# Moving the residual split of the weights from VectorE to GpSimd in a two-layer hybrid trunk

## The chip, the cores and the metric

The kernel runs on one core of a Trainium2 chip. The metric is the device time of one execution in microseconds (us). Each of the compared versions is run several times, and medians are compared.

## The reference

The reference is a decoder trunk of two layers on a sequence of 512 positions with 1024 channels, all in float32. Each layer does this:

```
h = RMSNorm(x)
[qA kA vA | qR kR vR gR | gateA gateB] = h @ w_in        # 9728 columns
A: windowed softmax attention, 3 groups (window, dilation) = (128,1), (512,4), (2048,16), 8 heads of 64,
   rotary on the first quarter of each head; the groups are weighted by their softmax denominators
B: retention, 4 heads, key 128, value 256, rotary on the whole key, RMS norm per head, silu(gR) on the output
x = x + (sigmoid(gateA) * (A @ w_a) + sigmoid(gateB) * (B @ w_b)) @ w_o
x = x + relu(RMSNorm(x) @ w_up)^2 @ w_down               # 4096 hidden columns
```

A final RMSNorm ends it. Nearly all of the work is in products of activations with weights.

## The kernel before

**Three products for one.** A float32 product is made of three products in the format fp32r, which keeps fewer bits: each operand is split into `hi`, the value rounded to fp32r, and `lo`, the rest. TensorE adds `w_hi*h_hi + w_hi*h_lo + w_lo*h_hi` in PSUM (`three`, lines 1075 to 1077). The activations are split once for each stage. The weights are split as they stream in, and this split is what the change touches.

**Units.** All weights come in units of 128 partitions x 2048 columns (1 MB), 82 for each layer, numbered through by `n`. A unit passes through four engines. SyncE loads it into `raw[s]` (`load`; s is the unit's number modulo 2) when the split of the unit before last is done. ScalarE rounds it to `w_hi[s]` in two halves of 1024 columns (`hi_halves`, line 393), when it has landed and the unit before last has been consumed by TensorE. The difference `w_lo[s] = raw[s] - w_hi[s]` is made in two halves too: this is `lo(n, s)`, line 683, on VectorE. TensorE waits for `lo_done`, half by half (`weights`), and does 48 matmuls of 512 columns for the unit, into two PSUM banks `pj[0]` and `pj[1]` one after the other; `w_a` has half-sized units.

**Order of the stages in a layer** (each engine has its own program with its own loops, and meets the others by semaphores alone):

- values, 6 units: `vA`.
- pairs, a loop over 4 head pairs with 6 units each. Units 0 to 2 are queries and keys of the three attention groups, unit 3 those of retention, unit 4 the retention values, unit 5 the retention gate. Each of the units 0 to 3 gives two tiles (u, o) that are rotated, in this order: ScalarE copies the bank to `rot` (line 465; only when the tile before has been written, `rot_out`), VectorE shuffles it to `swp` (766) and multiplies it by the sines (768), GpSimd multiplies `rot` by the cosines into `rcos` (663), VectorE adds the two into `qk` (773, 775 with a strided layout) or `qkR` (779). `rot`, `swp` and `rcos` have one buffer each. While TensorE goes through units 3 to 5 it does, between half tiles, the scores, transpositions and values of the attention (`scores`, `turn`, `values`) and the retention (`st`, `ret`). The first `scores` comes half a unit behind the end of unit 2 and needs all six rotated tiles of units 0 to 2. VectorE adds masks (790), decays (812), and at the end of a pair normalises and gates the retention (856 to 864).
- gates, 4 times 4 units: two gates, `w_b`, `w_a`. `gate` scales, ScalarE makes the sigmoid, `merge(p)` multiplies (926), adds (932), and splits the result into `m_hi` (940) and `m_lo` (942). The output projection reads these, k by k.
- output projection, 4 units: `x_add` (978), and the norm and split of the new `x` in `scale_and_split` (690 to 699).
- MLP, 4 times 8 units: 4 of `w_up` with `relu_square` (992 to 997), 4 of `w_down` with `x_add`.

GpSimd does `rcos` and three `memset` at the start, and nothing else. On VectorE the calls of `lo` stand in the order of its program, mostly ahead of the work on the unit's tiles:

```
for u in range(GROUPS):
    lo(n + u + 1, (u + 1) % 2)
    rotary(u, 0)
    rotary(u, 1)
lo(n + 4, 0)
masked(0)
rotary(3, 0)
```

Of the kernel before, what the change touches and what calls it, by code (L numbers as in the profile page):

```python
# [39 lines left out]
ALU = mybir.AluOpType  # L40
# [11 lines left out]
def trunk(nc, a):  # L52
# [6 lines left out]
    GROUPS, PAIRS = 3, 4  # L59
# [6 lines left out]
    CH = FF // D  # L66
# [7 lines left out]
    V_U, P_U, G_U, O_U, M_U = 2, 6, 4, 2, 8  # L74
    V0 = 0
    P0 = V0 + GROUPS * V_U
    G0 = P0 + PAIRS * P_U
    O0 = G0 + 4 * G_U
    M0 = O0 + 2 * O_U
    LU = M0 + CH * M_U  # L80
    LQ = LU - P0

    with ExitStack() as ctx:
# [13 lines left out]
        raw = [sb(f"w_raw{i}", [P, 2048], F32) for i in range(2)]  # L97
        w_hi = [sb(f"w_hi{i}", [P, 2048], F32R) for i in range(2)]
# [101 lines left out]
        hi_done = sem("hi_done")  # L200
# [448 lines left out]
        @block.gpsimd  # L649
        def _(pool):  # L650
            nc.gpsimd.memset(ones[:], 1.0).then_inc(const_set, 1)
            nc.gpsimd.memset(inv_d[:], 1.0 / D).then_inc(const_set, 1)
            nc.gpsimd.memset(eps[:], EPS).then_inc(const_set, 1)
            with pool.Fori(0, DEPTH) as l:
                with pool.Fori(0, PAIRS) as i:
                    J = l * PAIRS + i
                    q = l * LQ + i * P_U
                    for u in range(4):
                        for o in range(2):
                            pool.wait_ge(bank_free[o], q + u + 1 + BANK_CREDIT)  # L660
                            pool.wait_ge(rot_out, J * 8 + 2 * u + o + 1)
                            pool.wait_ge(tables_done, l + 1)
                            nc.gpsimd.tensor_tensor(rcos[:], rot[:], cosA if u < 3 else cosR,  # L663
                                                    ALU.mult).then_inc(rot_cos, 1)


        @block.vector
        def _(dve):
# [5 lines left out]
            dve.sem_inc(st_out, 1)  # L674
            dve.sem_inc(v_out, TB)
            dve.sem_inc(m_ready, 2)
            dve.sem_inc(lo_done, UNIT_CREDIT)

            def lo(n, s):

                for i, c in enumerate(HALVES):
                    dve.wait_ge(hi_done, n * 2 + i + 1)
                    nc.vector.tensor_tensor(w_lo[s][:, c], raw[s][:, c], w_hi[s][:, c],  # L683
                                            ALU.subtract).then_inc(lo_done, 1)

            def scale_and_split(J, k, g):

# [31 lines left out]
            for k in range(KT):  # L719
                dve.wait_ge(x_init, k + 1)  # L720
                if k == 0:
                    dve.wait_ge(gains_in, 16)
                if k == 2:

                    lo(0, 0)
                scale_and_split(0, k, gains[:, 0, :])
            dve.wait_ge(mask_in, 16)

            with dve.Fori(0, DEPTH) as l:
                nc.vector.tensor_scalar(gain[:].rearrange("p w k -> p (w k)"),  # L730
                                        gains[:, bass.ds(l * 2 + 1, 2), :].rearrange("p w k -> p (w k)"), 1.0, None,
                                        ALU.mult).then_inc(gain_set, 1)
                lo(l * LU + V0 + 1, 1)
                rms(2 * l)
                for g in range(GROUPS):
                    lo(l * LU + V0 + g * V_U + 2, 0)
                    for b in range(TB):
                        if b < TB - 1:
                            dve.wait_ge(v_done, (l * GROUPS + g) * (TB - 1) + b + 1)
                        else:  # L740
                            dve.wait_ge(mm_done, (l * LU + V0 + g * V_U + 2) * 2 + MM_CREDIT)
                        at_ = b if g == 0 else TB + b
                        nc.vector.tensor_scalar(vA[:, b, g * AW:(g + 1) * AW], vbank[b],
                                                rstd[:, at_:at_ + 1], None, ALU.mult).then_inc(v_out, 1)
                    if g < GROUPS - 1:
                        lo(l * LU + V0 + g * V_U + 3, 1)
                rms_spread(2 * l)
                dve.wait_ge(tables_in, l * 16 + 16)
                for i in range(4):
# [3 lines left out]
                with dve.Fori(0, PAIRS) as i:  # L753
# [73 lines left out]
                        nc.vector.tensor_tensor(silu[:, o, :], silu[:, o, :], (swp[:], prob[:, 0:S])[o],  # L827
                                                ALU.mult).then_inc(silu_done, 1)

                    for u in range(GROUPS):  # L830
                        lo(n + u + 1, (u + 1) % 2)
                        rotary(u, 0)
                        rotary(u, 1)
                    lo(n + 4, 0)
                    masked(0)
                    rotary(3, 0)
                    masked(1)
                    masked(2)
                    masked(3)
                    lo(n + 5, 1)  # L840
                    rotary(3, 1)
                    for s in range(4):
                        masked(4 + s)
                        st_decayed(s)
                    lo(n + 6, 0)
                    ret_copy(0)
                    u_copy()
                    gate_scale(0)
# [68 lines left out]
                def merge(p):  # L917

                    J = l * 4 + p
                    n = l * LU + G0 + p * G_U  # L920
                    q = l * LQ + G0 - P0 + p * G_U
                    for u, dst in ((2, sB), (3, sA)):
                        for o in range(2):
                            dve.wait_ge(gate_sigmoid, J * 4 + 4)
                            dve.wait_ge(mm_done, (n + u) * 2 + o + 1 + MM_CREDIT)
                            nc.vector.tensor_tensor(dst[:, o, :], pj[o][:], dst[:, o, :],
                                                    ALU.mult).then_inc(bank_free[o], 1)
                        if u == 2:
                            lo(n + 4, 0)
                    for o in range(2):  # L930
                        dve.wait_ge(bank_free[o], q + 4 + BANK_CREDIT)
                        nc.vector.tensor_tensor(sA[:, o, :], sA[:, o, :], sB[:, o, :], ALU.add).then_inc(merged, 1)
                    for o in range(2):
                        at_ = 2 * p + o
                        if isinstance(p, int):
                            mh, ml = m_hi[:, at_, :], m_lo[:, at_, :]
                        else:
                            mh, ml = (m[:, bass.ds(at_, 1), :].rearrange("p k s -> p (k s)") for m in (m_hi, m_lo))
                        dve.wait_ge(merged, J * 2 + o + 1)
                        nc.vector.tensor_scalar(mh, sA[:, o, :], 1.0, None, ALU.mult).then_inc(m_hi_done, 1)  # L940
                        dve.wait_ge(m_hi_done, J * 2 + o + 1)
                        nc.vector.tensor_tensor(ml, sA[:, o, :], mh, ALU.subtract).then_inc(m_ready, 1)

                g0 = l * LU + G0
                lo(g0 + 1, 1)
                gate(0, 0, 0)
                factors()
                u_scale(0)
# [2 lines left out]
                u_scale(2)  # L951
                u_scale(3)
                split_z(range(0, 4))
                lo(g0 + 2, 0)
                gate(0, 1, 0)
                split_z(range(4, 8))
                gate(0, 1, 1)
# [1 line left out]
                y_add(1)  # L959
                y_split(0)  # L960
                y_split(1)
                lo(g0 + 3, 1)
                y_add(2)
                y_add(3)
                y_split(2)
# [1 line left out]
                with dve.Fori(0, 3) as p:  # L967
                    merge(p)
                    for u in range(2):
                        lo(g0 + p * G_U + 5 + u, (1 + u) % 2)  # L970
                        for o in range(2):
                            gate(p + 1, u, o)
                    lo(g0 + p * G_U + 7, 1)
                merge(3)

                def x_add(n, t, o):
# [2 lines left out]

                dve.wait_ge(gain_set, l + 1)  # L980
                for u in range(4):
                    lo(l * LU + O0 + u + 1, (u + 1) % 2)
                    for o in range(2):
                        x_add(l * LU + O0 + u, 2 * u + o, o)
                        dve.wait_ge(bank_free[o], l * LQ + O0 - P0 + u + 1 + BANK_CREDIT)
                        scale_and_split(2 * l + 1, 2 * u + o, gain[:, 0, :])
# [10 lines left out]
                    nc.vector.tensor_tensor(u_lo[:, t % 8, :], relu2[:, o, :], u_hi[:, t % 8, :],  # L997
                                            ALU.subtract).then_inc(u_ready, 1)

                lo(l * LU + M0 + 1, 1)  # L1000
                for k in range(KT):
                    mm = nc.vector.tensor_scalar(gdiag[:, k, :], ident[:], gain[:, 1, k:k + 1], None, ALU.mult)
                mm.then_inc(gdiag_done, 1)
# [3 lines left out]
                    relu_square(0, 0, o)  # L1007
                with dve.Fori(0, CH - 1) as c:
                    for u in (1, 2, 3, 4, 5, 6, 7, 8):
                        lo(l * LU + M0 + c * M_U + u + 1, (u + 1) % 2)  # L1010
                        for o in range(2):
                            if 4 <= u < 8:
                                x_add(l * LU + M0 + c * M_U + u, 2 * (u - 4) + o, o)
                            else:
                                relu_square(c, u, o)
                for u in (1, 2, 3):
                    lo(l * LU + M0 + (CH - 1) * M_U + u + 1, (u + 1) % 2)
                    for o in range(2):
                        relu_square(CH - 1, u, o)
                for u in (4, 5, 6, 7):  # L1020
                    lo(l * LU + M0 + (CH - 1) * M_U + u + 1, (u + 1) % 2)
# [356 lines left out]
```

## Time and profile before

| | us |
|---|---|
| median of 3 runs | 2015.29 (2015.26 to 2016.15) |
| the profiled execution, its own time | 2016.15 |
| its span, from the first to the last instruction | 2014.3 |
| TensorE busy in matmuls | 1987.7 |
| VectorE busy | 1108.2 |
| ScalarE busy | 727.5 |
| GpSimd busy | 98.2 |

The profile is of one execution. Its span leaves out 1.85 us around the first and the last instruction. The mean granted clock of TensorE is 0.998 of full speed. Matmuls are pipelined and their ends are modelled, so their busy time says little of gaps; the starts of consecutive matmuls say more. In a timeline, a row's duration runs from the instruction's start to its end as recorded, and an instruction that is held up after its start shows it as a longer duration.

### The profile page before, as it was taken

What the parts mean: (1) busy time and instruction counts of PE and PEld (TensorE: products, weight loads), DVE (VectorE), ACT (ScalarE), POOL (GpSimd) and SP (SyncE); (2) the same over time, 40 slices, a digit from 0 to 9 for tenths busy, and PEclk for the clock granted to TensorE, in tenths of its full rate; (3) what the DMA queues carried; (4) which work ended last, traced back from release to release, by engine and by line L of the source; (5) the groups of instructions that cost most, each with busy time, mean ns of one, the idle gap of its engine ahead of it and who ended that gap; (6) DMA issues with size and microseconds to landing.
All of it is one profiled execution on the core that took longest, in us unless ns stands there. A gap on an engine that the chain in (4) does not pass through costs nothing.

```text
span 2014.3 us, 27151 instructions
## 1 busy us (share of the span) xinstructions
PE 1987.7 (99%) x9640; PEld 1656.1 (82%) x9640; DVE 1108.2 (55%) x1724; ACT 727.5 (36%) x1147; POOL 98.2 (5%) x71
## 2 busy tenths in 40 slices
PE   8999999999999999999999999999999999999999
PEld 7988888888888888888889888888888888888887
DVE  5466574747446635444635574757564565445355
ACT  4143535354223313223322534344432233223233
POOL 0010110200000000000001110202000000000000
PEclk9999999999999999999999999999999999999999
DMA  5321222212223233232333222213133323232321
GB/s 173 106 90 48 83 89 62 89 44 84 94 94 105 84 104 101 87 104 84 105 106 89 63 89 62 89 42 99 44 95 97 111 84 105 84 104 83 104 84 63
DMA packets 202544, 177.63 MB, mean 88 GB/s; under 512 B 8432, under 2 KB 192880, under 8 KB 202224
## 3 DMA queue, kind: packets, MB, share of 16 engines
q1 hardware_dynamic: 202192, 176.51, 27.8%
q8 instruction: 38, 0.62, 0.1%
q10 hardware_dynamic: 288, 0.28, 0.0%
q14 instruction: 26, 0.21, 0.0%
HBM read 174.54 MB, written 2.23 MB: 88 GB/s over the span
## 4 chain that ended last, share of the span: by engine, by line
PE 75%; DVE 14%; issue 7%; ACT 2%; POOL 1%; DVEq 0%; DMA 0%; ACTq 0%; POOLq 0%; SPq 0%
PE pj L1075 19%; PE pj L1077 19%; PE pj L1076 19%; DVE w_lo L683 4%; DVE swp L768 3%; PE yo L1184 2%; DVE swp L766 2%; PE rb L1210 2%; DVE probT L856 1%; PE pj L1234 1%; PE pj L1236 1%; PE pj L1235 1%; PE pt L1171 1%; PE sc L1124 1%; PE sc L1126 1%
## 5 line engine op out<-in xcount | busy, mean ns | idle before, releaser
L1075 PE MATMUL pj<-h_hi,w_hi 128*128 128x512 f32 x1408 | 558.2, 396 | 2.2 <-DVE sA L914 1.6
L1077 PE MATMUL pj<-h_hi,w_lo 128*128 128x512 f32 x1408 | 548.6, 390 | 0.0
L1076 PE MATMUL pj<-h_lo,w_hi 128*128 128x512 f32 x1408 | 548.4, 389 | 0.0
L393 ACT CAST w_hi<-w_raw 128x1024 fp32r<-128x1024 f32 x330 | 329.0, 1045 | 380.1 <-PE pj L1077 286.1
L683 DVE TENSOR_TENSOR w_lo<-w_raw,w_hi 128x1024 fp32r<-128x1024 f32 x330 | 404.4, 1267 | 82.7 <-ACT w_hi L393 82.0
L1075 PEld LDWEIGHTS pj<-h_hi,w_hi 128*128 128x128 f32 x1408 | 264.4, 188 | 61.8 <-DVE w_lo L683 5.5
L1077 PEld LDWEIGHTS pj<-h_hi,w_lo 128*128 128x128 f32 x1408 | 264.3, 188 | 56.1
L1076 PEld LDWEIGHTS pj<-h_lo,w_hi 128*128 128x128 f32 x1408 | 264.5, 188 | 54.9 <-issue 1.8
L1075 PE MATMUL pj<-z_hi,w_hi 128*128 128x512 f32 x640 | 252.6, 395 | 0.6 <-DVE sB L914 0.6
L1077 PE MATMUL pj<-z_hi,w_lo 128*128 128x512 f32 x640 | 252.2, 394 | 0.0
L1076 PE MATMUL pj<-z_lo,w_hi 128*128 128x512 f32 x640 | 252.2, 394 | 0.0
L978 DVE TENSOR_TENSOR x<-pj,x 128x512 f32<-128x512 f32 x80 | 55.2, 691 | 201.4 <-PE pj L1077 201.4
L663 POOL TENSOR_TENSOR rcos<-rot,tables 128x512 f32<-128x512 f32 x64 | 97.7, 1526 | 1307.1 <-ACT rot L465 1175.9
L1075 PEld LDWEIGHTS pj<-z_hi,w_hi 128*128 128x128 f32 x640 | 119.7, 187 | 30.3 <-issue 1.1
L1077 PEld LDWEIGHTS pj<-z_hi,w_lo 128*128 128x128 f32 x640 | 119.7, 187 | 29.8
L1076 PEld LDWEIGHTS pj<-z_lo,w_hi 128*128 128x128 f32 x640 | 119.7, 187 | 29.3
L992 DVE TENSOR_TENSOR relu<-relu,rstd_all 128x512 f32<-128x512 f32 x64 | 44.3, 692 | 90.4 <-ACT relu L607 89.8
L465 ACT COPY rot<-pj 128x512 f32<-128x512 f32 x48 | 28.2, 587 | 182.1 <-PE pj L1077 96.8
L476 ACT ACTIVATE prob<-prob,nmax 128x256 f32<-128x256 f32 (+1 forms) x128 | 62.4, 489 | 66.0 <-DVE nmax L790 65.6
L607 ACT ACTIVATE relu<-pj 128x512 f32<-128x512 f32 x64 | 38.3, 599 | 129.2 <-PE pj L1077 129.2
L1234 PE MATMUL pj<-w_hi,h_hi 128*128 128x256 f32 x256 | 79.4, 310 | 0.0
L790 DVE CUSTOM_DVE_ANT_0 prob<-sc,mask 128x256 f32<-128x256 f32 (+1 forms) x128 | 46.9, 404 | 56.6 <-issue 56.6
(185 smaller groups left out, 2358.1 us busy)
## 6 DMA issues: line engine op xcount, KB each, us to landing
w_raw<-in_w_in SPq DMA_DIRECT2D x152, 512.0 KB, 4.4
w_raw<-in_w_up SPq DMA_DIRECT2D x64, 512.0 KB, 4.4
w_raw<-in_w_down SPq DMA_DIRECT2D x64, 512.0 KB, 4.3
w_raw<-in_w_b SPq DMA_DIRECT2D x16, 512.0 KB, 4.0
w_raw<-in_w_o SPq DMA_DIRECT2D x16, 512.0 KB, 4.0
w_raw<-in_w_a SPq DMA_DIRECT2D x16, 256.0 KB, 3.0
x_nat<-in_x SPq DMA_DIRECT2D x2, 1024.0 KB, 7.0
tables<-in_tables SPq DMA_DIRECT2D x2, 1024.0 KB, 6.8
```

The costliest lines, as they stand in the source:

```text
L393: nc.scalar.copy(w_hi[s][:, c], raw[s][:, c]).then_inc(hi_done, 1)
L476: nc.scalar.activation(prob[:, c], prob[:, c], ACT.Exp, scale=-1.0, bias=nmax[:, at_, b % 2:b % 2 + 1], accum_out=den[:, at_, b % 2:b % 2 ...
L663: nc.gpsimd.tensor_tensor(rcos[:], rot[:], cosA if u < 3 else cosR, ALU.mult).then_inc(rot_cos, 1)
L683: nc.vector.tensor_tensor(w_lo[s][:, c], raw[s][:, c], w_hi[s][:, c], ALU.subtract).then_inc(lo_done, 1)
L768: nc.vector.tensor_tensor(swp[:], swp[:], sinA if u < GROUPS else sinR, ALU.mult).then_inc(rot_sin, 1)
L790: nc.vector.tensor_tensor_reduce(out=prob[:, c], in0=sc[:, (b % 2) * S + c.start:(b % 2) * S + c.stop], in1=mask[:, c], scale=-(DH ** -0.5 ...
L978: nc.vector.tensor_tensor(x[:, t, :], pj[o][:], x[:, t, :], ALU.add).then_inc(bank_free[o], 1)
L992: nc.vector.tensor_tensor(relu2[:, o, :], relu[:, o, :], rstd_all[:], ALU.mult).then_inc(relu_scaled, 1)
L1075: nc.tensor.matmul(out, w_hi[s][:, wc], acts[0], start=first, stop=False)
L1076: nc.tensor.matmul(out, w_hi[s][:, wc], acts[1], start=False, stop=False)
L1077: return nc.tensor.matmul(out, w_lo[s][:, wc], acts[0], start=False, stop=last)
L1234: nc.tensor.matmul(out, hh, w_hi[sl][:, w], start=(k == 0), stop=False)
```

## The change

The residual split moves from VectorE's program to GpSimd's. `lo` is now a function of GpSimd; the credit that `lo_done` starts with is given there too. VectorE keeps one half, the first of the first unit, in front of the other. GpSimd's program gets loops over the units of the value stage, of the pairs, and of the gates, the output and the MLP together. In a pair, `lo(n + u + 1)` stands ahead of the two `rcos` of unit u. The waits are the same: each half waits for ScalarE's rounding of that half (`hi_done`). All other calls of `lo` in VectorE's program are taken out, and nothing is put in their place.

```
+            pool.sem_inc(lo_done, UNIT_CREDIT)
+            def lo(n, s, halves=(0, 1)):
+                for i in halves:
+                    c = HALVES[i]
+                    pool.wait_ge(hi_done, n * 2 + i + 1)
+                    nc.gpsimd.tensor_tensor(w_lo[s][:, c], raw[s][:, c], w_hi[s][:, c],
+                                            ALU.subtract).then_inc(lo_done, 1)
+            pool.wait_ge(lo_done, 1 + UNIT_CREDIT)
+            lo(0, 0, (1,))
             with pool.Fori(0, DEPTH) as l:
+                with pool.Fori(0, GROUPS) as g:
+                    for u in range(V_U):
+                        lo(l * LU + V0 + g * V_U + u + 1, (u + 1) % 2)
                 with pool.Fori(0, PAIRS) as i:
                     J = l * PAIRS + i
+                    n = l * LU + P0 + i * P_U
                     q = l * LQ + i * P_U
-                    for u in range(4):
-                        for o in range(2):
+                    for u in range(P_U):
+                        lo(n + u + 1, (u + 1) % 2)
+                        for o in range(2 if u < 4 else 0):
                             pool.wait_ge(bank_free[o], q + u + 1 + BANK_CREDIT)
                             pool.wait_ge(rot_out, J * 8 + 2 * u + o + 1)
                             pool.wait_ge(tables_done, l + 1)
                             nc.gpsimd.tensor_tensor(rcos[:], rot[:], cosA if u < 3 else cosR,
                                                     ALU.mult).then_inc(rot_cos, 1)
+                with pool.Fori(0, (LU - G0) // 2) as j:
+                    for u in range(2):
+                        lo(l * LU + G0 + 2 * j + u + 1, (u + 1) % 2)
...
@@ vector
-            dve.sem_inc(lo_done, UNIT_CREDIT)
-            def lo(n, s):
-                for i, c in enumerate(HALVES):
-                    dve.wait_ge(hi_done, n * 2 + i + 1)
-                    nc.vector.tensor_tensor(w_lo[s][:, c], raw[s][:, c], w_hi[s][:, c],
-                                            ALU.subtract).then_inc(lo_done, 1)
...
-                    lo(0, 0)
+                    dve.wait_ge(hi_done, 1)
+                    dve.wait_ge(lo_done, UNIT_CREDIT)
+                    nc.vector.tensor_tensor(w_lo[0][:, HALVES[0]], raw[0][:, HALVES[0]], w_hi[0][:, HALVES[0]],
+                                            ALU.subtract).then_inc(lo_done, 1)
...
-                    for u in range(GROUPS):
-                        lo(n + u + 1, (u + 1) % 2)
-                        rotary(u, 0)
-                        rotary(u, 1)
-                    lo(n + 4, 0)
+                    for t in range(6):
+                        rotary(t // 2, t % 2)
                     masked(0)
                     rotary(3, 0)
```

## Rows read from the trace of the kernel before

**Rows 1.** The page, busy time, share of the span and instructions of each engine.

```profile
PE 1987.7 (99%) x9640; PEld 1656.1 (82%) x9640; DVE 1108.2 (55%) x1724; ACT 727.5 (36%) x1147; POOL 98.2 (5%) x71
```

**Rows 2.** Waits: who waited for whom, us in total, times, longest.

```profile
ACT w_hi L393 <- PE pj L1077: 286.1, 40, 9.2
DVE x L978 <- PE pj L1077: 201.4, 70, 4.9
...
PEld pj L1075 <- DVE w_lo L683: 5.5, 8, 1.2
...
PE rb L1197 <- DVE qkR L779: 5.3, 8, 0.7
```

**Rows 3.** Instructions that write `w_lo` and `rcos`: count, ns min/median/max.

```profile
L683 DVE TENSOR_TENSOR w_lo<-w_raw,w_hi x330: 1209/1220/2320, 13.9 to 1994.4; 128x1024 fp32r<-128x1024 f32 x165
...
L663 POOL TENSOR_TENSOR rcos<-rot,tables x64: 1283/1310/2173, 95.2 to 1403.8; 128x512 f32<-128x512 f32 x64
```

**Rows 4.** VectorE's groups by shape: busy us, mean ns of one, idle before.

```profile
L766 DVE STREAM_SHUFFLE swp<-rot 128x512 f32<-128x512 f32 x48 | 35.7, 744 | 0.0
L775 DVE TENSOR_TENSOR qk<-rcos,swp 128x512 f32<-128x512 f32 x32 | 34.2, 1069 | 1.1
...
L773 DVE TENSOR_TENSOR qk<-rcos,swp 128x512 f32<-128x512 f32 x16 | 11.1, 692 | 0.5
```

**Rows 5.** Timeline of VectorE: start us, us, what, idle before and its releaser.

```profile
13.87 2.36 DVE L683 TENSOR_TENSOR w_lo<-w_raw,w_hi 128x1024 fp32r<-128x1024 f32 x2 [0.23 <-ACT w_hi L393]
...
124.06 1.07 DVE L775 TENSOR_TENSOR qk<-rcos,swp 128x512 f32<-128x512 f32 x1
...
283.16 1.23 DVE L768 TENSOR_TENSOR swp<-swp,tables 128x512 f32<-128x512 f32 x1
...
285.03 3.44 DVE L683 TENSOR_TENSOR w_lo<-w_raw,w_hi 128x1024 fp32r<-128x1024 f32 x2
...
294.68 2.36 DVE L683 TENSOR_TENSOR w_lo<-w_raw,w_hi 128x1024 fp32r<-128x1024 f32 x2
...
303.39 1.07 DVE L775 TENSOR_TENSOR qk<-rcos,swp 128x512 f32<-128x512 f32 x1
...
606.95 1.28 DVE L932 TENSOR_TENSOR sA<-sA,sB 128x512 f32<-128x512 f32 x2
...
609.66 0.69 DVE L942 TENSOR_TENSOR m_lo<-sA,m_hi 128x512 fp32r<-128x512 f32 x1
```

**Rows 6.** Timeline of GpSimd, rotation of a later pair.

```profile
282.53 1.31 POOL L663 TENSOR_TENSOR rcos<-rot,tables 128x512 f32<-128x512 f32 x1 [7.13 <-ACT rot L465]
285.95 1.44 POOL L663 TENSOR_TENSOR rcos<-rot,tables 128x512 f32<-128x512 f32 x1 [2.11 <-ACT rot L465]
...
296.07 2.13 POOL L663 TENSOR_TENSOR rcos<-rot,tables 128x512 f32<-128x512 f32 x1 [2.96 <-ACT rot L465]
```

**Rows 7.** Timeline of ScalarE: first pair, later pair, last merge.

```profile
105.05 0.59 ACT L465 COPY rot<-pj 128x512 f32<-128x512 f32 x1 [2.96 <-PE pj L1077]
...
281.72 0.59 ACT L465 COPY rot<-pj 128x512 f32<-128x512 f32 x1 [7.99 <-DVE qk L773]
282.21 2.00 ACT L393 CAST w_hi<-w_raw 128x1024 fp32r<-128x1024 f32 x2
...
606.34 2.00 ACT L393 CAST w_hi<-w_raw 128x1024 fp32r<-128x1024 f32 x2 [3.60 <-PE pj L1077]
```

**Rows 8.** Timeline of TensorE: start, first and later pair, output projection.

```profile
27.04 0.60 PE L1056 MATMUL rb<-inv_d,ssum 128*128 128x1 f32 x4 [0.53 <-DVE h_lo L699]
...
126.62 0.60 PE L1161 MATMUL sc<-qk 64*128 64x128 f32 x6
...
305.96 0.94 PE L1161 MATMUL sc<-qk 64*128 64x128 f32 x12
...
610.34 0.39 PE L1075 MATMUL pj<-m_hi,w_hi 128*128 128x512 f32 x1
```

**Rows 9.** Busy us of each engine in the MLP of the first layer.

```profile
650.00:1008.00 358.00, 358.00 (x1565) 291.99 (x1563) 180.55 (x229) 111.67 (x146) 0.00 (x0) 1.00 0.30 94
```

More of the change, by code:

```diff
@@ L732, in _ @@
                                         ALU.mult).then_inc(gain_set, 1)
-                lo(l * LU + V0 + 1, 1)
                 rms(2 * l)
                 for g in range(GROUPS):
-                    lo(l * LU + V0 + g * V_U + 2, 0)
                     for b in range(TB):
@@ L744, in _ @@
                                                 rstd[:, at_:at_ + 1], None, ALU.mult).then_inc(v_out, 1)
-                    if g < GROUPS - 1:
-                        lo(l * LU + V0 + g * V_U + 3, 1)
                 rms_spread(2 * l)
@@ L839, in _ @@
                     masked(3)
-                    lo(n + 5, 1)
                     rotary(3, 1)
@@ L844, in _ @@
                         st_decayed(s)
-                    lo(n + 6, 0)
                     ret_copy(0)
@@ L927, in merge @@
                                                     ALU.mult).then_inc(bank_free[o], 1)
-                        if u == 2:
-                            lo(n + 4, 0)
                     for o in range(2):
@@ L942, in merge @@
                         nc.vector.tensor_tensor(ml, sA[:, o, :], mh, ALU.subtract).then_inc(m_ready, 1)
-                g0 = l * LU + G0
-                lo(g0 + 1, 1)
                 gate(0, 0, 0)
@@ L953, in _ @@
                 split_z(range(0, 4))
-                lo(g0 + 2, 0)
                 gate(0, 1, 0)
@@ L961, in _ @@
                 y_split(1)
-                lo(g0 + 3, 1)
                 y_add(2)
@@ L969, in _ @@
                     for u in range(2):
-                        lo(g0 + p * G_U + 5 + u, (1 + u) % 2)
                         for o in range(2):
                             gate(p + 1, u, o)
-                    lo(g0 + p * G_U + 7, 1)
                 merge(3)
@@ L981, in _ @@
                 for u in range(4):
-                    lo(l * LU + O0 + u + 1, (u + 1) % 2)
                     for o in range(2):
@@ L998, in relu_square @@
                                             ALU.subtract).then_inc(u_ready, 1)
-                lo(l * LU + M0 + 1, 1)
                 for k in range(KT):
@@ L1009, in _ @@
                     for u in (1, 2, 3, 4, 5, 6, 7, 8):
-                        lo(l * LU + M0 + c * M_U + u + 1, (u + 1) % 2)
                         for o in range(2):
@@ L1016, in _ @@
                 for u in (1, 2, 3):
-                    lo(l * LU + M0 + (CH - 1) * M_U + u + 1, (u + 1) % 2)
                     for o in range(2):
@@ L1020, in _ @@
                 for u in (4, 5, 6, 7):
-                    lo(l * LU + M0 + (CH - 1) * M_U + u + 1, (u + 1) % 2)
                     for o in range(2):
```

## The prediction

> **What bounds the kernel now.** I read the page's engine shares first. TensorE is busy for 99% of the span, VectorE for 55%, GpSimd for 5% [rows 1]. Then the list of waits: what TensorE waits for is small. It waited 5.5 us for `w_lo` and 5.3 us for the rotated retention keys (`qkR`) in the whole execution; the large waits are those of ScalarE and VectorE for TensorE [rows 2]. So TensorE's own stream sets the time, at its full granted clock, and VectorE's some 403 us in `w_lo` (330 times 1.22 us [rows 3]) are a price only where TensorE waits for VectorE. Taking them off VectorE can give back at most the waits of [rows 2], 10.8 us. What matters is whether the new home of this work makes TensorE wait more.
>
> Next, how GpSimd and VectorE get on together. Its only large operation now is `rcos`, 128x512, 1.31 us median but up to 2.17; `w_lo` on VectorE has 1.22 as its median and 2.32 as its longest [rows 3]. The timelines say why. `rcos` ran from 282.53 to 283.84. The multiplication `swp` was issued at 283.16 and took 1.23 instead of 0.69 us: it ended 0.55 after `rcos` did [rows 4, 5, 6]. The pair of `w_lo` halves at 285.03 took 3.44 instead of 2.36: `rcos` was issued at 285.95 under the first half and was served before the second. The `rcos` issued at 296.07 under a `w_lo` pair that ended at 297.04 (294.68 + 2.36) ended at 298.20, 1.16 after it [rows 5, 6]. So an operation of GpSimd with two SBUF inputs and one of VectorE with two SBUF inputs exclude each other for a whole instruction, and the one that waits goes next. The shuffle, with one input, keeps its 0.74 us [rows 4].
>
> **The change part by part.** Removed from VectorE: 329 of 330 `w_lo` halves; one (the first half of the first unit) stays. Added to GpSimd: the same 329. In GpSimd's queue the two halves of unit u+1 stand ahead of the two `rcos` of unit u. Nothing of SyncE, ScalarE and TensorE moves.
>
> *Price of one half on GpSimd.* The trace has none. From below: VectorE's 1.22 us for the same work [rows 3]. From above: twice the 1.30 us of a free 512-column `rcos`, 2.6. Nearest is `rcos` itself; it holds the pair of engines for 1.16 after a blocker, so I take 2.3 of hold (twice 1.16) and 1.2 to 2.6 as ends. GPSIMD Engine Reference (the Trainium skill), section 3.1, has a two-input fp32 operation of 2048 columns at 4497 ns against VectorE's 2293, 1.96 times. By that ratio a half would be an estimated 2.4 us long and its hold some 2.25, and the sum below some 2 us smaller (0.25 for each later pair, 0.15 for each first one, 0.1 for each merge). The same page's section 4.1 gives such work to VectorE: a rule against this change.
>
> *Units that TensorE works through without attention (values, gates, output, MLP; 58 of 82 per layer).* A unit is 48 matmuls, 10.9 to 11.2 us. The casts of the next unit start as it starts and take 2.0; two halves on GpSimd end by about 3.0 + 4.6 + what VectorE's operations push in between (0.5 to 2), 8 to 10 us after the start, and the second half is first needed 2.7 us into the next unit. Hidden. In the MLP VectorE has 180.6 busy of 358 us [rows 9]; its relu work gets pushed by up to two holds, but the last tile that the down projection waits for is worked off before the next cast, so no hold meets it. I put 0 here; if that cover is gone it is up to one hold for each of 8 chunks, 18 us.
>
> *Rotation in a later pair (3 pairs per layer, 6 in all).* Here the exclusion meets a serial chain: ScalarE copies `rot`, VectorE shuffles, multiplies, GpSimd makes `rcos`, VectorE adds, and only then may ScalarE copy the next `rot`. I follow the pair at 267 us from the copy at 281.72 [rows 7], with 0.59 for a copy, 0.2 to 0.3 from its end to `rcos`, 0.75 shuffle, 0.55 a plain two-input hold, 0.95 to 1.05 for the strided add [rows 4, 5, 7].
> Tile (0,1): `rcos` ends 283.84, multiply 284.4. The casts have begun at 282.21, so the first half of the next unit waits already: to 286.7. The add, behind it, ends 287.25.
> Tile (1,0): copy to 287.9, while the second half holds until 289.55; multiply 290.1, `rcos` 291.25, add 292.3.
> Tile (1,1): copy 292.95, `rcos` 294.45, multiply 295.0, half to 297.3, add 298.25.
> Tile (2,0): second half to 300.55, multiply 301.1, `rcos` 302.25, add 303.35.
> Tile (2,1): copy 304.0, `rcos` 305.5, multiply 306.05, half to 308.35, add 309.3 (before: 303.39 + 1.07 = 304.46 [rows 5]).
> TensorE reaches the scores, which need this last add, at 305.96 [rows 8], so slack of 1.5 us is used and it stands until 309.4: 3.4 lost. The bank releases on the way stay in time by 0.5 to 1 us. Work behind the add (the masks, the rotation of the retention keys) moves with TensorE, so nothing is won back. The wait for `qkR` stays too: a half behind the last `rcos` pushes the add as VectorE's own half does now. Sum: 6 x 3.4 = 20.4. Five holds lie in this chain, so each 0.1 us of hold is 0.5 us of a pair.
>
> *Rotation in a layer's first pair (2).* Copies wait for banks (as at 105.05 [rows 7]), which cuts the chain to three holds: the add ends at 127.4 instead of 125.1, and the scores are due at 126.62 [rows 5, 8]: 0.8 lost, 1.6 in all.
>
> *Last merge before the output projection (2).* VectorE adds, makes `m_hi` and `m_lo` of both tiles in 606.95 to 610.35, TensorE takes the seventh tile at 610.34 [rows 5, 8]. The casts for the next unit run from 606.34 [rows 7], so the first half on GpSimd is issued at 607.5, under the first add, and is served before the second; before, VectorE did `w_lo` after the merge. Second add 607.55 + 2.3 + 0.55 = 610.4; second half to 612.7; `m_hi`, `m_lo` 613.65: 3.4 late, and the last tile 0.3 more. 2 x 3.7 = 7.4. If `m_hi` is not excluded, 0.3 less.
>
> *Start.* VectorE's `w_lo` pair at 13.87 loses its second half (1.15), but GpSimd's takes 2.3 in front of the next add, and TensorE already waits for the last `h_lo` at 27.04 [rows 5, 8]: +1.2.
>
> *Entry to the gates.* Halves push the z splits by about 3 us; the pair that VectorE no longer does gives 2.35 back there and TensorE's first z tile comes 0.2 later. Put at 0; ends -1 and +3 per layer.
>
> Sum: 20.4 + 1.6 + 7.4 + 1.2 = 30.6. The profiled execution took 2016.15 us (span 2014.3), 0.86 over the median of the runs, so 2015.3 + 30.6 = 2046.
>
> **Rivals.**
> *GpSimd keeps the engines' shared path (slower, more).* Every handover in the trace is with one GpSimd operation alone; with two queued, the second may follow the first ahead of a waiting VectorE. Then the multiply waits for both halves as well: by the same walk the chain of a later pair ends 8.2 late, of a first pair 5.2, so 6 x 8.2 + 2 x 5.2 + 7.4 + 1.2 = 68: 2083. Against it: the waiting one went next in every case seen.
> *Relief (faster).* If long holds fell where VectorE has no two-input work, the chain would stay under 305.9, and TensorE's waits for `w_lo` and `qkR` would go: up to -10.8, 2005 to 2012. It decides at a hold of 1.57 us: below it the five holds fit into the slack of 1.5 us. For it: VectorE is idle for 45% of the span; against it: the chain above, and `rcos` at 1.3 for half the columns.
> *No change.* A hold near VectorE's 1.2: the pairs break even, the merge loses 1.4 twice, the starts a little: 2015 to 2020. The same result comes if the moved work is covered everywhere.
> *A slower operation.* With holds of 2.6 the sum is 30.6 + 6 x 1.5 + 2 x 0.9 + 2 x 0.6 = 42.6: 2058; rounding on the way out (`w_lo` is fp32r) could make it 3 us or more: 2078. VectorE shows no surcharge for that type (1.22 for 1024 columns against 0.69 for 512 [rows 3, 4]).
>
> **How the numbers follow.** Forecast with holds of 2.2 to 2.6: 0.62 (2036 to 2060). GpSimd keeps the path 0.10, slower operation 0.10, relief 0.11, no change or up to 10 us lost 0.07. The range that leaves out relief and the small-loss cases in part, and the far end of the two slow ones, is 2025 to 2083. Faster by over 0.2% (4 us, about what a measurement of this kernel can tell from no change) 0.12, within it 0.06, slower 0.82.
>
> **What would show it.** Right: VectorE's busy time falls by about 400 us less what waiting adds inside its two-input rows (`swp`, `qk` near 2 us and more), GpSimd's rises to 800 us or above; TensorE waits for `qk` at the scores, 8 times, and for `m_lo` twice; the later pairs last some 3.4 us longer, the first ones 0.8. Wrong: a GpSimd half under 1.6 us, two-input operations of VectorE that keep 0.69 us beside it, or new waits of TensorE in the MLP.

## The result and the profile after

The kernel after takes 2062.94 us (median of 4 runs, 2061.61 to 2064.8), the kernel before 2015.28 beside it: a ratio of 1.024, 95% interval 1.022 to 1.025. It is slower by 47.7 us where 30.6 were forecast. That is inside the stated range of 2025 to 2083, and 3 us above the band of 2036 to 2060 to which the forecast gave 0.62. The page of after, in its first section and its first group of the fifth (busy us, mean ns of one, idle before and its releaser), against [rows 1]:

```profile
PE 1999.9 (97%) x9640; PEld 1665.5 (81%) x9640; DVE 947.0 (46%) x1395; ACT 729.1 (35%) x1147; POOL 932.1 (45%) x400
...
L661 POOL TENSOR_TENSOR w_lo<-w_raw,w_hi 128x1024 fp32r<-128x1024 f32 x329 | 835.2, 2560 | 940.6 <-ACT w_hi L393 926.9
```

GpSimd took over 835 us of work. VectorE lost 329 instructions of 1.22 us, 401 us, yet its busy time fell by 161 only: 240 us came back as waiting inside its own rows. The instructions that write `w_lo` and `rcos`, against [rows 3], and VectorE's groups by shape, against [rows 4]:

```profile
L661 POOL TENSOR_TENSOR w_lo<-w_raw,w_hi x329: 2342/2403/5376, 14.7 to 2041.2; 128x1024 fp32r<-128x1024 f32 x165
...
L680 POOL TENSOR_TENSOR rcos<-rot,tables x64: 1291/1656/1763, 98.7 to 1441.7; 128x512 f32<-128x512 f32 x64
```

```profile
L991 DVE TENSOR_TENSOR relu<-relu,relu 128x512 f32<-128x512 f32 x64 | 94.1, 1470 | 2.2
...
L786 DVE TENSOR_TENSOR qk<-rcos,swp 128x512 f32<-128x512 f32 x32 | 67.0, 2094 | 20.6 <-POOL rcos L680 20.1
L784 DVE TENSOR_TENSOR qk<-rcos,swp 128x512 f32<-128x512 f32 x16 | 27.7, 1731 | 0.5
```

A half takes 2.40 us at the median on GpSimd, twice VectorE's 1.22. The strided add (786) went from 1.07 to 2.09 us, the plain one (784) from 0.69 to 1.73. The list of waits shows what of this reached TensorE, against [rows 2]:

```profile
PE sc L1154 <- DVE qk L786: 23.1, 8, 3.6
...
PE pj L1068 <- DVE m_lo L946: 6.4, 2, 3.2
...
PE rb L1190 <- DVE qkR L790: 6.2, 8, 0.8
```

TensorE waits for `qk` at the scores 8 times and for `m_lo` twice, where it waited for neither. Its waits for `w_lo` in the pairs are gone; the one for `qkR` stayed.

Both kernels issue the same 9640 matmuls in the same order, so their starts can be subtracted one from another, and each stretch in which the difference grows is a loss with a place. The spans differ by 45.5 us, and the rows add up to 45.2:

| place | forecast | measured |
|---|---|---|
| start of layer 1 | 1.2 | 3.3 |
| first pairs, 2 | 1.6 | 1.7 |
| later pairs, 6: wait at the scores | 20.4 | 22.0 |
| later pairs: slower matmuls behind it | 0 | 8.2 |
| later pairs: old waits for `w_lo` gone | within the 20.4 | -2.2 |
| entry to the gates, 2 | 0 | 4.5 |
| last merges, 2 | 7.4 | 9.2 |
| begin of layer 2 | 0 | -3.1 |
| MLP | 0 | 1.6 |

Two of the rows hold stretches at TensorE's lower clock that aren't the change's. The profiled execution of before has one at 1023 us, and that of after has none there: this is 1.4 of the 3.1 us at the begin of layer 2. After has one at 686 us, where before has none: this is the 1.6 in the MLP. Kernels with all the split on VectorE show the first in two of three cases and the second in all three. The windows of before at 1023 and of after at 686 (the third number from the end is the granted clock):

```profile
1023.00:1026.00 3.00, 3.00 (x9) 2.52 (x10) 1.98 (x6) 2.24 (x3) 0.00 (x0) 0.51 0.04 16
```

```profile
686.00:689.00 3.00, 3.00 (x9) 2.32 (x8) 1.38 (x6) 0.00 (x0) 0.00 (x0) 0.50 0.76 240
```

Now the chain of the later pair whose walk the prediction gives, in the timelines. GpSimd, VectorE, ScalarE and TensorE of after (start us, duration us, what, idle before and its releaser), against [rows 5 to 8]; the pair begins 9.0 us later than before (copy at 290.70 for 281.72):

```profile
291.51 1.30 POOL L680 TENSOR_TENSOR rcos<-rot,tables 128x512 f32<-128x512 f32 x1 [4.96 <-ACT rot L465]
292.76 5.65 POOL L661 TENSOR_TENSOR w_lo<-w_raw,w_hi 128x1024 fp32r<-128x1024 f32 x2
298.37 1.74 POOL L680 TENSOR_TENSOR rcos<-rot,tables 128x512 f32<-128x512 f32 x1
...
303.38 6.05 POOL L661 TENSOR_TENSOR w_lo<-w_raw,w_hi 128x1024 fp32r<-128x1024 f32 x2
```

```profile
293.39 2.77 DVE L784 TENSOR_TENSOR qk<-rcos,swp 128x512 f32<-128x512 f32 x1
...
297.60 1.37 DVE L779 TENSOR_TENSOR swp<-swp,tables 128x512 f32<-128x512 f32 x1
...
304.01 3.16 DVE L786 TENSOR_TENSOR qk<-rcos,swp 128x512 f32<-128x512 f32 x1
...
315.02 3.08 DVE L786 TENSOR_TENSOR qk<-rcos,swp 128x512 f32<-128x512 f32 x1
```

```profile
301.31 0.59 ACT L465 COPY rot<-pj 128x512 f32<-128x512 f32 x1 [4.53 <-DVE qk L786]
...
312.34 0.59 ACT L465 COPY rot<-pj 128x512 f32<-128x512 f32 x1 [4.55 <-DVE qk L786]
```

```profile
318.24 1.65 PE L1154 MATMUL sc<-qk 64*128 64x128 f32 x12 [3.59 <-DVE qk L786]
...
320.41 0.63 PE L1069 MATMUL pj<-h_lo,w_hi 128*128 128x512 f32 x1
320.84 0.63 PE L1070 MATMUL pj<-h_hi,w_lo 128*128 128x512 f32 x1
```

Read them against each other. The add issued at 293.39 stands for one GpSimd half and ends at 296.16; 0.03 us later ScalarE may make the next copy. The second half, not released before 298.4, holds back the multiply at 297.60 (1.37 instead of 0.69) and stands ahead of `rcos`. In the next unit the same again, then the last add from 315.02 to 318.10, and 0.14 later the scores start. ScalarE's copies lie 11.03 us apart from unit to unit (301.31, 312.34): the chain has become as long as TensorE's unit of 10.9 and 11.2, and has no slack left.

The last rows show a second price. Two matmuls in a row start 0.43 us apart, where 0.23 is usual. The windows of this stretch and of one with the same wait (us, then busy time and count of TensorE, its weight loads, VectorE, ScalarE, GpSimd; granted clock, DMA share, GB/s):

```profile
318.00:323.00 5.00, 4.76 (x20) 3.87 (x21) 0.81 (x7) 2.62 (x7) 2.33 (x1) 0.50 0.22 53
1332.00:1337.00 5.00, 4.25 (x28) 3.57 (x29) 1.53 (x7) 2.62 (x7) 2.95 (x2) 1.00 0.10 23
```

Behind the wait of 3.59 us the granted clock is 0.50, the lower of the two levels (1.2 GHz), and 20 matmuls started in 5 us; behind one of 3.60 at 1332 it stayed at 1.00, with 28. Five of the six later pairs lost 0.9 to 2.3 us in this way, one nothing. TensorE: Matmul & The Clock Gate (the Trainium skill), Part 1, has 512-column matmuls start 426.7 ns apart at the lower clock; the trace agrees, with 0.43 us from 320.41 to 320.84.

### The profile page after: what moved, and what is told of

The parts are those of the page before. It is cut to its first block, busy times and chain, and to the rows that moved or that the text cites. A ratio compares the mean times of both kernels' runs of the same rounds, so it can differ in the third digit from the quotient of the medians.

```text
span 2059.9 us, 27318 instructions
## 1 busy us (share of the span) xinstructions
PE 1999.9 (97%) x9640; PEld 1665.5 (81%) x9640; DVE 947.0 (46%) x1395; ACT 729.1 (35%) x1147; POOL 932.1 (45%) x400
## 4 chain that ended last, share of the span: by engine, by line
PE 74%; DVE 10%; issue 7%; POOL 4%; ACT 4%; DMA 0%; DVEq 0%; POOLq 0%; ACTq 0%; SPq 0%
PE pj L1068 20%; PE pj L1069 19%; PE pj L1070 19%; POOL rcos L680 3%; DVE qk L786 2%; PE yo L1177 2%; PE rb L1203 2%; POOL w_lo L661 1%; DVE silu L867 1%; DVE probT L862 1%; ACT w_hi L393 1%; DVE qkR L790 1%; PE sc L1117 1%; PE sc L1119 1%; PE sc L1118 1%
## 5 line engine op out<-in xcount | busy, mean ns | idle before, releaser
L661 POOL TENSOR_TENSOR w_lo<-w_raw,w_hi 128x1024 fp32r<-128x1024 f32 x329 | 835.2, 2560 | 940.6 <-ACT w_hi L393 926.9
L989 DVE TENSOR_TENSOR relu<-relu,rstd_all 128x512 f32<-128x512 f32 x64 | 49.5, 773 | 116.4 <-ACT relu L607 116.2
L991 DVE TENSOR_TENSOR relu<-relu,relu 128x512 f32<-128x512 f32 x64 | 94.1, 1470 | 2.2
L612 ACT CAST z_hi<-relu 128x512 fp32r<-128x512 f32 x64 | 39.9, 623 | 154.0 <-DVE relu L991 154.0
```

The lines of the kernel that those rows point to most:

```text
L661: nc.gpsimd.tensor_tensor(w_lo[s][:, c], raw[s][:, c], w_hi[s][:, c], ALU.subtract).then_inc(lo_done, 1)
L989: nc.vector.tensor_tensor(relu2[:, o, :], relu[:, o, :], rstd_all[:], ALU.mult).then_inc(relu_scaled, 1)
L991: nc.vector.tensor_tensor(relu2[:, o, :], relu2[:, o, :], relu[:, o, :], ALU.mult).then_inc(relu2_done, 1)
```

## The experiments

Each ran against the kernel before on the same chip. First, which share belongs to the pairs. The split of their units goes back to VectorE; the rest stays on GpSimd.

```
+                    for u in range(GROUPS):
+                        lo(n + u + 1, (u + 1) % 2)
+                        rotary(u, 0)
+                        rotary(u, 1)
+                    lo(n + 4, 0)
...
-                    for u in range(P_U):
-                        lo(n + u + 1, (u + 1) % 2)
```

> The changed kernel, with the residual split of the pair stage back on VectorE and all other units still on GpSimd. Theory A (exclusion between two-input operations of GpSimd and VectorE, met by the serial chain of the rotation): the eight pairs are as before the change, so of the 45.5 us the 28 to 30 of the pairs go, and what is left is the start (3), the entry to the gates (2 each), the last merges (4 to 5 each), less 1.5 to 3 at the layer boundary: 2027 to 2034 us. Theory B (the halves simply come late to TensorE, in every stage, because GpSimd takes twice the time): TensorE waits for w_lo outside the pairs too, 2045 us or more.

Measured: 2032.16, ratio 1.008 (1.006 to 1.010). TensorE's starts don't shift in any pair. What stays are the gates (+2.2 twice), the last merges (+5.4, +6.0), some 2 at the start, and the gain of 1.9 at the begin of layer 2. So the pairs carry some 31 of the 48 us, and 17 lie elsewhere, twice the 8.6 forecast.

Next, whether shorter holds help (a hold is the time for which a running operation of one engine keeps one of the other's waiting): each half in two pieces of 512 columns.

```
+                    for c in (slice(i * 1024, i * 1024 + 512), slice(i * 1024 + 512, i * 1024 + 1024)):
+                        mm = nc.gpsimd.tensor_tensor(w_lo[s][:, c], raw[s][:, c], w_hi[s][:, c], ALU.subtract)
```

> The changed kernel, with each half of the split as two GpSimd instructions of 512 columns. The work and the total time in which the two engines exclude each other stay the same; one wait of VectorE for a running GpSimd instruction is at most 1.2 us instead of 2.3. Theory A (a chain of single waits, each as long as one instruction): the later pairs win back most of their loss, the merges half of theirs: 2018 to 2032 us. Theory B (the shared path is full during the rotation, some 10.5 of 10.9 us per unit): no gain, 2055 to 2068 us, since the pieces also cost GpSimd a start each.

Measured: 2048.22, ratio 1.016 (1.014 to 1.018); neither theory had it. The list of waits of this kernel:

```profile
DVE qk L787 <- POOL rcos L681: 37.6, 16, 2.5
...
PE sc L1155 <- DVE qk L787: 17.1, 6, 2.9
```

VectorE now waits up to 2.5 us for `rcos`, since four pieces stand ahead of it in GpSimd's queue. The sum of the holds in the chain is one part of the cost; GpSimd's own order is the other.

The bound of relief: the split is cut to 8 columns (the rest of `w_lo` stays zero).

```
+                    c = slice(c.start, c.start + 8)
```

> The changed kernel, with the split on GpSimd cut to 8 of each half's 1024 columns; the rest of w_lo is zero from the start, so the third product of each weight adds next to nothing to the result and takes the same time. All waits and the order stay. Theory A: TensorE's own stream bounds the kernel, and taking the split off VectorE is worth only TensorE's former waits: 2003 to 2012 us. Rival (a wait or an order that the move brought costs, whatever the operation's length): 2030 us or more.

Measured: 2001.85, ratio 0.993 (0.991 to 0.995). With next to no split on either engine the kernel gains 14 us. That is all that relief could win, so the kernel after loses some 61 us to the length of the split on GpSimd. It is also more than the 10.8 us that the prediction set as the most. That bound left out two waits of TensorE at the gates, which the list of before has and the one of this kernel doesn't:

```profile
PE pj L1075 <- DVE sA L914: 1.6, 2, 0.8
...
PE pj L1075 <- DVE sB L914: 0.6, 2, 0.3
```

The same, but GpSimd also writes the other 1016 columns and reads nothing for them (the rest of `w_lo` is zero again).

```
+                    nc.gpsimd.tensor_tensor(w_lo[s][:, few], raw[s][:, few], w_hi[s][:, few], ALU.subtract)
+                    nc.gpsimd.memset(rest, 0.0).then_inc(lo_done, 1)
```

> The changed kernel, with the split of each half on GpSimd cut to 8 columns and a memset of the other 1016, so that GpSimd writes as many columns as in the changed kernel and reads next to none; these columns of w_lo are zero. Theory A, in the form that what excludes is GpSimd's reading: VectorE's two-input rows stay at 0.69 us beside a memset, and the time is that of the kernel with 8 columns, 2000 to 2006 us. Rival (any GpSimd instruction excludes VectorE's two-input ones): swp, qk and relu rows grow by part of a memset's length, and the time is above that kernel's by what a hold of 1 us or so makes in the chain, 2005 to 2020 us.

Measured: 2004.54, ratio 0.994 (0.993 to 0.996). GpSimd's rows and VectorE's group by shape:

```profile
L664 POOL MEMSET w_lo<- x329: 934/947/956, 14.9 to 1983.4; 128x1016 f32 x165
```

```profile
L788 DVE TENSOR_TENSOR qk<-rcos,swp 128x512 f32<-128x512 f32 x32 | 34.4, 1076 | 1.1
```

311 us of writing on GpSimd leave VectorE's strided add at 1.08 us. So GpSimd's writing alone excludes nothing here; what excludes is a GpSimd operation that reads.

Now the wait itself, without any work on GpSimd: in the kernel before, VectorE makes one or two reciprocals of unused data ahead of the last rotation add of each pair.

```
+                        if t == 5:
+                            nc.vector.reciprocal(silu[:, 0, :], rstd_all[:])
+                            nc.vector.reciprocal(silu[:, 1, 0:256], rstd_all[:, 0:256])
```

> The kernel before the change, with two reciprocals on VectorE (512 and 256 columns, some 5 us, into a buffer that is free there) ahead of the last rotation add of units 0 to 2, in each of the eight pairs. No work of GpSimd is added. TensorE should wait some 3.6 us at the first scores of each pair, which is 29 us. Theory A1 (a wait of this length also costs TensorE its clock for a while): matmuls behind it start 427 ns apart instead of 227 for about 2 us of lost time in most pairs, 2053 to 2062 us. Theory A2 (the slow matmuls of the changed kernel come from GpSimd's reads or from something else in it): 227 ns behind the wait, 2042 to 2047 us.

> The kernel before the change with one reciprocal of 512 columns (3.35 us) ahead of the last rotation add of units 0 to 2 in each pair. TensorE's wait at the first scores is then some 1.6 to 1.9 us, about half of that with both reciprocals. Theory A1 (the clock falls only behind the longer wait): no slow matmuls behind it, 8 x 1.7 = 14 us, 2028 to 2032 us. Theory A2 (any wait of over a microsecond costs the clock): slow matmuls for 1.5 to 2.5 us more in each pair, 2040 to 2048 us.

Measured: 2060.19, ratio 1.0215 (1.020 to 1.023), with two, and 2042.68, ratio 1.0135 (1.012 to 1.015), with one. Waits at the scores of 3.3 us (8 times) cost 4.4 to 5.9 a pair, waits of 1.7 cost 2.8 to 3.7. So a pair pays 1.1 to 2.5 us beyond the wait, whoever makes it. With one reciprocal the time lies in the band of A2, but not by its mechanism: directly behind the wait the clock holds (1.00 in the windows 218 to 230 and 310 to 322). TensorE's timeline of the short delay, and its row of before for the same instruction:

```profile
219.58 0.94 PE L1163 MATMUL sc<-qk 64*128 64x128 f32 x12 [1.73 <-DVE qk L777]
...
228.58 0.55 PE L1173 MATMUL pt<-ident,prob 128*128 128x128 f32 x3 [1.38 <-ACT prob L476]
```

```profile
224.22 0.55 PE L1171 MATMUL pt<-ident,prob 128*128 128x128 f32 x3 [0.33 <-ACT prob L476]
```

Before, TensorE waited 0.33 for the second softmax tile (`prob`); now 1.38. The late `qk` makes the scores late, VectorE's `w_lo` pair is in front of their mask, and the mask, exponential, retention rotation and second mask follow in series. So a wait short enough to leave the clock alone costs a second one of 1.05 here. In two of the eight pairs the clock fell after all, behind this second wait, and cost 0.8 us more; the window of the first of them:

```profile
322.50:325.50 3.00, 3.00 (x16) 2.78 (x15) 0.77 (x5) 2.13 (x6) 0.00 (x0) 0.50 0.00 0
```

In the kernel after no `w_lo` pair stands before the mask: its pair with the clock at 1.00 has no second wait, and in the other five TensorE, slowed, comes to this place so late that 0.54 us of the loss is given back.

If GpSimd's order matters, one half belongs between the two `rcos`, in pieces (first edit) or whole (second):

```
-                        lo(n + u + 1, (u + 1) % 2)
+                        if u >= 4:
+                            lo(n + u + 1, (u + 1) % 2)
                         for o in range(2 if u < 4 else 0):
+                            lo(n + u + 1, (u + 1) % 2, (o,))
```

> Pieces of 512 columns on GpSimd as in the kernel with quarters, and in units 0 to 3 of a pair the two pieces of the first half stand ahead of the unit's first rcos and the two of the second half ahead of its second, instead of all four ahead of both. Theory C (in the kernel with quarters it was GpSimd's own queue that took the place of the exclusion: rcos stood behind the four pieces, and VectorE waited 2.5 us for it twice in each pair): a walk with holds of 1.16 puts the last add 0.3 to 0.8 us behind its due time instead of 2.5 to 3, so the pairs come back to about their old length, less the wait for qkR: 2020 to 2030 us. Rival (the sum of the holds is what counts): 2043 to 2052 us as with quarters.

> The changed kernel with its whole halves, in the new order alone: first half ahead of a unit's first rcos, second half ahead of its second. Theory A with C: the order alone doesn't help, since each half now stands in front of an add (two holds of 2.3 in each unit's chain, and rcos no longer late): the walk ends 5 us behind the due time instead of 3.7, 2062 to 2075 us. Rival (the order is what matters, not the length of a hold): 2050 us or less.

Measured: 2036.62, ratio 1.010 (1.009 to 1.012), in pieces; 2086.06, ratio 1.035 (1.033 to 1.037), with whole halves. In pieces the wait at the scores is 0.2 us, and the wait for the second `prob` is there again (1.33): a later pair loses 1.2 by both, and 0.4 in all, as the wait for `qkR` is gone. The start, the gates and the merges lose what they lost, which is why the total missed its band. With whole halves the order alone doesn't help, as expected, but the time is 11 us above the band: each tile has a hold in front of its multiply or add, and the halves come too late as well. The waits of that kernel:

```profile
PE sc L1156 <- DVE qk L788: 27.1, 8, 3.8
PEld pj L1070 <- POOL w_lo L661: 9.2, 12, 1.0
```

The last merge: GpSimd does no split of the output units before VectorE has made the last `m_lo`.

```
+                pool.wait_ge(m_ready, (l * 4 + 3) * 2 + 2 + 2)
```

> The changed kernel, with one wait more: GpSimd begins the split of the output projection's second unit only when VectorE has written the last m_lo. Theory A (in the last merge GpSimd's halves stand between VectorE's adds and splits): TensorE's waits for m_lo go, 3.8 us and 5.4 us with the slow matmuls behind them, 2052 to 2056 us. Rival (the unit's split then comes late instead, or the merge was slow for another reason): 2060 us or more.

Measured: 2055.8, ratio 1.020 (1.018 to 1.022). The shift of the merges is gone in both layers, and no wait came in its place.

The entry to the gates, in the same manner: the halves of the third gate unit wait for all eight `z_lo`.

```
+                lo(l * LU + G0 + 1, 1)
+                pool.wait_ge(split_done, l * KT + KT)
+                lo(l * LU + G0 + 2, 0)
```

> The kernel after, with one wait more in each layer: GpSimd makes the halves of the third gate unit (g0 + 2) only when VectorE has made all eight `z_lo`, the place that this unit's split had, nearly, in the kernel before. Theory A (the +2.24 us of each layer at the entry to the gates come from these two halves, queued at 485.72 under VectorE's `U` and `z_lo` products and served one ahead of a gate release and one inside the second four `z_lo`): the shift at 477.4 and 484.8 us of the old time goes, and as VectorE does no split there either, some of the time is even less than before; the total is 4 to 6 us below the kernel after, 2057 to 2059, and `z_lo` x4 takes about 2.5 us instead of 6.28. Theory B (the lateness comes from the copies of `y_sum` on ScalarE or from the wait before the gates, not from these halves): no change, 2062 to 2064. If the halves are then too late themselves, TensorE waits for `w_lo` in the third unit and the total lies between or above.

Measured: 2068.67, ratio 1.026 (1.024 to 1.027), not faster than the kernel after. VectorE's timeline of after and of this kernel in the same place, then what TensorE waits for in this one:

```profile
489.37 6.28 DVE L875 TENSOR_TENSOR z_lo<-z,z_hi 128x512 fp32r<-128x512 f32 x4
```

```profile
484.42 2.48 DVE L878 TENSOR_TENSOR z_lo<-z,z_hi 128x512 fp32r<-128x512 f32 x4
...
490.06 5.09 DVE L888 TENSOR_TENSOR y_lo<-y_sum,y_hi 128x512 fp32r<-128x512 f32 x2
```

```profile
489.57 0.49 PE L1071 MATMUL pj<-z_hi,w_hi 128*128 128x512 f32 x1 [2.84 <-POOL w_lo L661]
```

The halves are what lengthened `z_lo` (6.28 to 2.48 us once they are gone), but the third unit needs them right there: TensorE waits 2.84 for `w_lo`, and they push `y_lo` instead. The 2.2 us came back as 2.6 in layer 1 and 4.1 in layer 2, where the clock fell behind the wait. There is no room for 4.8 us of GpSimd at this place, in either order.

Two more, on where the work may lie. Only the split of the MLP's units (32 of 82 a layer) on GpSimd, all others on VectorE as before:

```
+                with pool.Fori(0, (LU - M0) // 2) as j:
```

> The split on GpSimd in the MLP alone (64 of 164 units), on VectorE everywhere else as before. Theory A: it is hidden there in either place, although VectorE's relu rows grow by GpSimd's holds: 2012 to 2017 us, the lower end if the shorter stop at the layer boundary is due to the move in the MLP. Rival (the holds in the relu chain make TensorE wait in the down projection): 2020 us or more, 0.6 us or more for each of 8 chunks.

Measured: 2016.2, ratio 1.0004 (0.9995 to 1.0013). VectorE's squaring in this kernel takes 1471 ns, in the kernel before 692:

```profile
L1003 DVE TENSOR_TENSOR relu<-relu,relu 128x512 f32<-128x512 f32 x64 | 94.2, 1471 | 2.2
```

The interference is as large as anywhere, 50 us in this one group, and costs nothing, since nobody waits. Last, the cure for what [rows 2] showed, with all work on VectorE: in each pair the halves that stood before the wait for `qkR` or came late for `w_lo` change their place in its program.

```
                     masked(3)
-                    lo(n + 5, 1)
                     rotary(3, 1)
...
                         st_decayed(s)
+                        if s == 0:
+                            lo(n + 5, 1)
...
+                    lo(n + 7, 1)
```

> The kernel before the change, all of the split on VectorE, with two of its calls moved: the split of unit 5 of a pair behind the rotation of the retention keys and the first decay, and the split of the next pair's (or the gates') unit 1 to the end of the pair, behind the reciprocal's start. Theory A (TensorE's waits are the only gain there is): the wait for qkR (0.73 in each pair) and the one for w_lo at unit 1 (0.4 in six pairs) go, 5.8 + 2.2 = 8 us, and perhaps 1 at the gates: 2005 to 2010 us. Rival (the moved calls come late to TensorE, or what waits behind them on VectorE takes their place): 2014 us or more.

Measured: 2008.72, ratio 0.997 (0.996 to 0.998): faster than both kernels, as expected. TensorE's waits for `qkR` (0.73 us in each pair) and for `w_lo` in the pairs are gone.

## Why the forecast was right, and where it fell short

**The mechanism and the direction.** Right: exclusion of whole instructions, meeting a serial chain with one buffer. The sum was too small by 17 us, mainly since what a wait does behind itself and the entry to the gates had no term. The write-only run settles what kind of GpSimd operation excludes. SBUF — State Buffer (the Trainium skill), section Who interferes with whom, states it so: a VectorE operation with two SBUF inputs contends with a GpSimd operation that reads SBUF, not with one that only writes. The runs agree: 1.08 us beside 311 us of memset, 2.09 beside the subtractions.

**Price of a half.** 2.3 us of hold was taken from `rcos`; the median is 2.40 of length, and the second half of the pair at 292.76 ended (298.41) 2.25 after the add that it followed (296.16). Right.

**Rotation in a later pair.** The walk put the last add's end at 309.3, with the pair's copy at 281.72; in after the copy lies at 290.70 and the add ends at 318.10, 0.2 before 309.3 + 8.98. At the scores TensorE falls behind by 3.63 to 3.71 us; less 0.37 for the vanished wait for `w_lo` that is 3.3, against 3.4. Right in size. What failed is the sentence that work behind the add moves with TensorE and the sum 6 x 3.4 = 20.4 that rests on it: it has no term for what a wait does behind itself. The delay runs without GpSimd show that such a term is there, as a second wait or as slower matmuls; in the kernel after it is the matmuls. Measured 28.0, so 7.6 were missing, the largest part of the 15 us by which the spans' difference exceeds the sum. (A slip without weight: by the same walk the hold at which the chain fits is 2.3 less a fifth of 3.4, 1.62, and not 1.57.)

**First pairs.** 0.83 and 0.85 against 0.8.

**Entry to the gates.** Put at 0, with ends of -1 and +3; measured 2.24 twice. The sentence that the pair which VectorE no longer does gives 2.35 back was too hopeful: the third unit's halves fall on the second four `z_lo`, which take 6.28 instead of 2.48 us, 3.8 more than before against 2.3 won ahead of them, and the gate behind them frees its bank too late. Nor did the waiting operation go next here, as the prediction's rule has it: five of VectorE's passed the half that was issued at 485.72. Making the halves wait doesn't mend it, as the unit needs them at once.

**Last merges.** 3.7 each was forecast, 3.81 and 5.37 measured; GpSimd's pair, VectorE's rows and TensorE's wait of the first:

```profile
629.92 5.16 POOL L661 TENSOR_TENSOR w_lo<-w_raw,w_hi 128x1024 fp32r<-128x1024 f32 x2 [0.85 <-ACT w_hi L393]
```

```profile
630.00 2.89 DVE L936 TENSOR_TENSOR sA<-sA,sB 128x512 f32<-128x512 f32 x1
632.81 2.56 DVE L944 TENSOR_SCALAR m_hi<-sA 128x512 fp32r<-128x512 f32 x1
```

```profile
636.14 0.50 PE L1068 MATMUL pj<-m_hi,w_hi 128*128 128x512 f32 x1 [3.19 <-DVE m_lo L946]
```

The second add waits for one half, `m_hi` for the other: that `m_hi`, a `tensor_scalar` from SBUF to SBUF with one input, is excluded too was a guess of the forecast and is seen here (2.56 us, where 0.42 is its length undisturbed). The same section of SBUF — State Buffer (the Trainium skill) counts `tensor_scalar` among the operations that can take the shared pair, in a mode with two ports; the trace agrees, with 2.56 us. The 1.5 more in layer 2 are slower matmuls (granted clock 0.86 in 1644 to 1656).

**Start.** 1.2 against 3.3. The add is pushed as told (14.98, 2.89 us long) and TensorE waits 1.44 for the last `h_lo` instead of 0.53. Missing was the next step: the second unit's half on GpSimd, for which TensorE waits 1.07 at 31.48, and slow matmuls behind it.

**MLP.** 0 was right: the run with the MLP alone shows it. The 1.6 at 686 us in the table come in nine of the experiments.

**The rivals.** GpSimd keeping the path is out: adds and multiplies got in between two halves each time. Relief is what the run with 8 columns shows, 14 us and not at most 10.8, out of reach while GpSimd reads. A slower operation is out by 2.40.

**Open.** Why TensorE enters layer 2 some 1.7 us sooner in most of the kernels in which GpSimd splits the MLP's units: the profile puts the old wait (1.65 us) to no engine. And why one of the six waits of 3.6 us leaves the clock as it is.

## What to carry to other kernels

Moving elementwise work from VectorE to GpSimd isn't adding an engine where both read SBUF: count each hold against the serial chains that VectorE is in, not against its idle share. Do so only in stages where nobody waits for VectorE (the MLP here), and for a bottleneck engine add to each new wait what comes behind it, another late chain or a lower clock. With an engine idle for 45% of its time, ordering its queue won 7 us where relieving it lost 48.

## What the runs showed of the hardware

A waiting instruction got in between two of the other engine's when these were spaced by waits or by an operation with one SBUF input. It didn't when five of VectorE's with two inputs stood back to back: the half issued at 485.72 was done at 491.09, so it had started at about 488.8, beside the gate product that reads PSUM, and `U` and four `z_lo` had passed it with 0.62 us each. Directly behind a wait of 1.7 us TensorE's clock stayed at 1.00 in all eight pairs, and it fell in two of them behind a second one of 1.4 that ended 9 us later. Behind a wait of 2.8 to 2.9 us (the kernel with pieces) it fell in six of six, behind one of 3.3 in eight of eight, behind one of 3.6 in the kernel after in five of six.
